# Gate products of mixer B issued together behind the value products

## The edit

In steps 16 and later the gate products of a step are held back until its third part, behind the value products; in steps 0 to 15 nothing changes. How many gate products a step has stays as it was.

```diff
                             before = GATE_DONE[s - 1] if s else 0
                             until = before + -(-(GATE_DONE[s] - before) * (part + 1) // 3)
-                            while done < until:
+                            while done < until and (s < 16 or part == 2):
                                 gate_matmul(done)
                                 done += 1
```

## What the kernel has to compute

```python
proj = h @ w_in
qa, ka, va, cq, ckv, kpe, glog = jnp.split(proj, cuts, axis=-1)
...
ya = sliding_window_attention(qa, ka, va, a_sinks, rel_table) @ w_oa   # mixer A, window 128
...
yb = causal_block_attention(qb, kb, vb) @ w_ob                         # mixer B, causal, 8 heads
gates = jax.nn.sigmoid((glog + b_gate).astype(jnp.float32)).astype(x.dtype)
ga, gb = gates[..., :D_MODEL], gates[..., D_MODEL:]
return (ga * ya + gb * yb) @ w_o
```

## Where the time went without the edit

| | before |
|---|---|
| time, median of 3 runs | 1359.59 us (1358.22 to 1359.94) |
| profiled execution: its time, its span | 1358.1 us, 1356.3 us |
| PE (TensorE matmul) busy | 1187.9 us, 88% |
| DVE (VectorE) busy | 575.5 us, 42% |
| ACT (ScalarE) busy | 464.4 us, 34% |
| mean granted clock of TensorE | 0.962 |
| gate products (L981), all of them | 253.4 us in 512 matmuls |
| scores of mixer B (L1038) | 128 matmuls, 193.1 to 963.7 us |

### Its profile

How to read it: one execution, slowest core, us unless ns; L and a number is a source line. 1 busy time by engine, 2 the same in 40 slices (tenths; PEclk the granted TensorE clock), 3 DMA queues, 4 the chain that set the end, 5 groups by cost and what they waited for, 6 DMA issues and landing times. The chain is left out here.

```text
span 1356.3 us, 15327 instructions
## 1 busy us (share of the span) xinstructions
PE 1187.9 (88%) x5415; PEld 662.1 (49%) x5418; DVE 575.5 (42%) x1277; ACT 464.4 (34%) x1107; POOL 302.6 (22%) x310
## 2 busy tenths in 40 slices
PE   6889999989997999887489799999899989998772
PEld 5754554557783343322167444445577734333220
DVE  5436763348553222211354467533494622222113
ACT  5123553352231333322242235433532313333220
POOL 5622000017410222111144120000373112222110
PEclk9999999999997999999889999999999979999996
DMA  7331310230547999999632113103306479999995
GB/s 263 88 84 31 125 62 1 63 123 22 217 167 308 419 419 419 420 420 418 247 147 82 43 32 125 63 0 63 125 20 261 191 309 419 419 419 420 419 404 212
DMA packets 72570, 287.81 MB, mean 212 GB/s; under 512 B 15915, under 2 KB 21122, under 8 KB 46880
## 3 DMA queue, kind: packets, MB, share of 16 engines
q1 hardware_dynamic: 59322, 263.16, 50.0%
q0 software_dynamic: 9728, 16.81, 3.3%
q10 hardware_dynamic: 3430, 6.71, 1.4%
HBM read 278.76 MB, written 24.64 MB: 224 GB/s over the span
## 5 line engine op out<-in xcount | busy, mean ns | idle before, releaser
L1265 PE MATMUL bank<-expert_gate_up,xeT 128*64 128x512 f32 x1024 | 238.7, 609 | 32.7 <-DMA expert_gate_up<-w_exp_up_dram 31.2
L981 PE MATMUL bank<-hT,ring 128*128 128x512 f32 x512 | 253.4, 603 | 2.4 <-ACT gate_tanh L610 1.6
L1747 DVE TENSOR_TENSOR gu<-bank,gu_half 64x512 f32<-64x512 f32 x64 | 43.7, 683 | 329.9 <-ACT gu_half L788 329.9
L1265 PEld LDWEIGHTS bank<-expert_gate_up,xeT 128*64 128x64 f32 x1024 | 77.5, 140 | 186.0 <-issue 133.7
L1850 POOL DMA_INDIRECT y_rows<-y_expert,idx_scatter x64 | 63.8, 998 | 363.8 <-ACT y_expert L808 321.3
L1288 PE MATMUL bank<-expert_down,heT 128*64 128x512 f32 x512 | 124.0, 603 | 20.4 <-issue 20.4
L981 PEld LDWEIGHTS bank<-hT,ring 128*128 128x128 f32 x512 | 83.8, 191 | 64.2 <-issue 58.7
L788 ACT ACTIVATE gu_half<-bank 64x512 f32<-64x512 f32 x64 | 38.0, 594 | 224.3 <-PE bank L1265 224.3
L1824 POOL TENSOR_TENSOR w_oab_lo<-ring,w_oab_hi 128x512 fp32r<-128x512 f32 x32 | 46.1, 1462 | 303.1 <-ACT w_oab_hi L703 303.1
L1540 DVE TENSOR_REDUCE unit_stats<-bank 128x1 f32<-128x128 f32 (+3 forms) x64 | 31.5, 492 | 125.1 <-PE bank L1040 125.1
L674 ACT ACTIVATE probs<-bank,unit_stats 128x128 f32<-128x128 f32 (+3 forms) x64 | 33.8, 528 | 102.2 <-DVE unit_stats L1541 102.2
(11 more groups left out here) (199 smaller groups left out, 1971.2 us busy)
## 6 DMA issues: line engine op xcount, KB each, us to landing
expert_gate_up<-w_exp_gate_dram SPq DMA_DIRECT2D x64, 1024.0 KB, 22.7
expert_gate_up<-w_exp_up_dram SPq DMA_DIRECT2D x64, 1024.0 KB, 26.1
expert_down<-w_exp_down_dram SPq DMA_DIRECT2D x64, 1024.0 KB, 27.6
ring<-w_in_dram SPq DMA_DIRECT2D x10, 2048.0 KB, 10.6
ring<-w_o_dram SPq DMA_DIRECT2D x4, 2048.0 KB, 11.1
y_loaded<-y_rows SPq DMA_DIRECT2D x8, 1024.0 KB, 8.0
ring<-w_in_dram SPq DMA_DIRECT2D x4, 1024.0 KB, 9.9
ring<-w_ob_dram SPq DMA_DIRECT2D x2, 2048.0 KB, 7.6
```

The source lines that it names most:

```text
L981: ins = pe.matmul(b[:, :], w[:, k, col:col + P], hT[:, k, :], start=k == 0, stop=k == KD - 1)
L1265: ins = pe.matmul(bank[2 + e % 2][n * SLOTS:(n + 1) * SLOTS, :], xeT[:, e // 2 % 2, n * 4 + c, e % 2 * SLOTS:(e % 2 + 1) * SLOTS], w[:, n ...
L1747: dve.tensor_tensor(r[0:SLOTS, :], bank[2 + e % 2][0:SLOTS, :], gtmp[0:SLOTS, e % 2, :], ALU.add).then_inc(gsm, 1)
```

## Expected

TensorE's own stream was taken to bound mixer B's steps with gate products. Seams of -3.1 to +3.1 us, plus 0 to 1 us for first steps, led to 1360.0 us, range 1356.3 to 1363.8.

## On the chip

The edit saved 0.53% of the run time.

| | before | after |
|---|---|---|
| time, median of 4 runs each | 1359.76 us (1358.22 to 1360.55) | 1351.35 us (1351.29 to 1351.96) |
| ratio, 95% interval | | 0.9947 (0.9932 to 0.9962) |
| profiled execution: its time, its span | 1358.1 us, 1356.3 us | 1351.29 us, 1349.5 us |
| mixer B, first to last scores, layer 0 and layer 1 | 98.49 and 98.48 us | 96.96 and 96.96 us |
| the rest of the span | 1159.3 us | 1155.6 us |

The changed kernel is faster by 8.4 us in this comparison.

A forecast was written before the change was run, and what follows sets the result against it.

The forecast's parts named there:

- TensorE bounds these steps: In 31 steps of mixer B per layer that hold gate products, TensorE is busy 20.00 us of 20.00.
- no wait would arise: Inside mixer B, scaled probabilities would be ready about 2.5 us before their transposes, so no wait was expected.
- the entry and exit of the value products: In mixer B, one entry and one exit of the values stay in each odd step; the entry costs 0.10 us.
- a gate product loses 0.05 us behind the causal product: In mixer B, a gate product takes 0.91 us behind the short causal product, against 0.86 before scores.
- the first step of mixer B: Where mixer A's longer softmax ends, a wait of at most 0.5 us a layer; first steps add 0 to 1.
- the seam of the transposes behind the causal product: In mixer B's new order, transposes following the causal product cost 0 to 0.10 us instead of 0.05.
- two semaphore waits: At transposes behind the causal product, unhidden by a long product; if in full, 0.06 us more in 62 steps, 1363.3 us.
- The lighter load: Transposes behind the causal product have lighter weights than the gate product, 141 ns against 190.
- its span of -3.1 to +3.1: Seam at the causal product in mixer B: 62 steps times -0.05 to +0.05 us.

## Looking back

### Why the prediction was wrong

**The main cause.** TensorE's stream bounds the steps of mixer B. Before, a gate product, whose weights take 190 ns to load, stood 31 times a layer right behind the causal product, a bf16 product that streams for only 0.059 us, and its first half then took 0.483 us instead of 0.429. The change puts transposes there, with loads of 141 ns, which lose only 0.005 us. That is 31 x 0.049 = 1.52 us a layer, and mixer B measured 98.48 to 98.49 us before and 96.96 after, in each layer, in both traces of each kernel. When both gate products were put between transposes and values, mixer B took the same 96.96 us; when one was left behind the causal product, it stayed at 98.48 and the kernel's time did not change (ratio 1.0001, 0.9988 to 1.0013). When the causal product was left out of the kernel before, a gate product behind the scores took 0.433 us for its first half. The change gives 3.05 us by this cause. These runs show that it is the causal product ahead of the gate product that costs; that the length of the weight load is the reason fits every seam measured but was not tested by itself.

**What was right.** That TensorE bounds these steps, that no wait would arise (in the steps read in the changed kernel TensorE is not idle, and the probabilities are ready 2.59 us ahead of their transposes, where 2.5 had been forecast), that the entry and exit of the value products cost the same wherever they stand (0.094 and 0.10 us), and that a gate product loses 0.05 us behind the causal product. At the first step of mixer B, where up to 0.5 us a layer was allowed for mixer A's longer softmax, nothing showed: the 1.53 us of the stretch are already accounted for by the 1.52 of the seams.

**The step that failed.** The prediction put the seam of the transposes behind the causal product at 0 to 0.10 us, and took the middle, 0.05, for its time, on the ground that two semaphore waits would no longer be hidden behind a long product. So it set as much cost against the 0.05 it took away and came to nothing. It measured 0.005 us: two waits for semaphores raised well before cost no more than that, even behind a product of 0.059 us. The lighter load, which stood in the same sentence, fits what was measured. The sum should have been -3.05 us, which was the end of its span of -3.1 to +3.1. From the starting value of 1359.59 us that gives 1356.5, just inside the range of 1356.3 to 1363.8; the other 5.2 us to the measured 1351.35 are not this step's.

**The second miss: how much one time of this kernel says.** Three runs of before lay within 1.7 us of each other. The starting value of 1359.59 us was their median, and the range added almost nothing to the span of the seams for the spread of such runs. Over 58 further runs the same kernel took 1352.52 to 1359.78 us, with medians of 1357.01, 1357.21 and 1357.06; only 12 of the 58 were at 1358.22 us or above, where all of the first four were. The first four runs of the changed kernel lay between 1351.29 and 1351.96, twelve later ones between 1349.44 and 1357.29. The difference of 8.4 us was thus a gain of some 3 to 5 us, a starting value some 2.5 us too high, and a median of the changed kernel 0.9 us below its later one. Four times of before as high as the first four would be rare if all executions were alike, so the occasions may differ too; no run settles that.

**Where the executions differ.** Outside mixer B the traces of one and the same program differ by 3.1 us. In one, the clock stood at 1.2 GHz for 3.4 us right behind an idle time of 2.55 us of TensorE, and products came 0.43 us apart; in the other it stayed at 2.4 GHz behind the same idle time and they came 0.23 apart, which had made 1.64 us by the 24th product. Later waits in the faster execution gave half of it back, and the difference grew to 1.81 us by the end of the stage because a wait for VectorE took 1.63 us in the slower one and 0.60 in the faster. With the causal product left out of the kernel that wait took 1.54 us though the clock had stayed at 2.4 GHz in the output projection ahead of it, so its cause is open. The other stretches were not traced.

**What stays open.** Two kernels have mixer B at 96.96 us, the changed one and that with the gate products between transposes and values. Their mean times lie 4.2 us (95% interval 2.7 to 5.7) and 4.8 us (3.9 to 5.6) under that of before in the same session. The seams are 3.05 of it. About 1 to 2 us more is not assigned. It may be how low-clock stretches fall when the work behind mixer B comes earlier, or chance. For the first speaks that, from mixer B of layer 1 to the last product, all three traces with the change in that layer (365.16 to 366.42 us) are shorter than all four without it (366.97 to 367.24), with the clock falling at another place, or not at all, in the output projection; no run shows which brings about which. In layer 0 the traces show no such order, and with the change in layer 0 alone the time fell by 1.8 us (0.0 to 3.5), where its seams give 1.5, which does not tell.

### What to carry to other kernels

Where TensorE's stream is the bound, look at what stands behind its shortest products: here a product with a load of 190 ns lost 0.054 us each time that it stood behind one of 0.059 us, and transposes, with a load of 141 ns, lost 0.005 in the same place. Read such seams as differences between starts of neighbours, averaged over all steps, since busy times of matmuls hide them; and before a seam is charged for a semaphore, find one in the trace where the semaphore had long been raised. Before a difference under 1% is explained, take a second trace of the unchanged kernel and compare it stretch by stretch: a difference between those two cannot be the change's. And follow a loss to the end of its stage, as later waits can give part of it back.

### What the runs showed of the hardware that was not expected

- Semaphore waits already met showed next to no cost in the stream: a transpose behind the causal product, with two of them ahead, took 0.114 us against 0.109.
- Entering the value products, which use 64 columns of the array instead of 128, costs 0.094 us behind a gate product and behind transposes alike, and leaving them about 0.10 (0.07 ahead of scores of 384 columns). Their first weight load begins at 246.47 us, within 0.01 us of their first matmul, where other loads begin while the matmul ahead still streams (one for the scores of 245.66 us at 245.23). That the change of columns is the reason was not isolated.
- After the same 2.55 us of idle time, the granted clock fell to 1.2 GHz for 3.4 us in one execution and not in another of the same program.
- With the clock at 2.4 GHz throughout, a stretch of 98.5 us repeated to 0.01 us, while the whole kernel spread over 7.3 us (1352.52 to 1359.78, 58 runs).
